# Attention's lag, the place of its normalisation, the first layer norm's steps, the mixture's tiles and the first x buffers, in an eight-core encoder layer

## The edit

- The normalisation of P by the inverse sum moves from VectorE (four `tensor_scalar` a unit) to ScalarE (four `activation` Copy with a scale). VectorE keeps the reciprocal.
- At step t the scores are those of unit t-5 (LAG = 5), not t-8. The steps after the 64th are 64 to 72, not 64 to 75, and stand behind pw units 1, 3, 5, 7 and out units 0 to 4.
- The first layer norm leaves steps 5 to 7: chunk c has its first VectorE part in step 6 + 2c, its ScalarE part in the next and its second VectorE part in the one after. Its tiles move into two slots of the weight ring, its scratch tiles are its own, and the later weight loads wait for the store of its result.
- The mixture's tile of 16 rows is cut into mixC (conv) and mixM (attention), with a load and a semaphore each.
- The first four x blocks have a buffer each, the first weight loads are placed anew, and the squares of x blocks 1 and 3 are summed on VectorE.
- The residual buffers rotate by n % 3 from the start.

```diff
@@ -55,6 +59,11 @@
     return 4 if j == 0 else 6 + 4 * j
+LAG = 5
 def stat_pairs(t):
...
@@ -62,9 +71,16 @@
-LN0_STEP = {5: (0, 1), 6: (2, 3, 4), 7: (5, 6, 7)}
-TAIL_PW = {1: 64, 4: 65, 7: 66}
-TAIL_OUT = {1: 67, 3: 68, 5: 69, 7: 70, 9: 71, 11: 72, 12: 73, 13: 74}
+LN0_FIRST = 6
+TAIL_PW = {1: 64, 3: 65, 5: 66, 7: 67}
+TAIL_OUT = {0: 68, 1: 69, 2: 70, 3: 71, 4: 72}
+def ln0_chunk(t):
+    c, odd = divmod(t - LN0_FIRST, 2)
+    return c if 0 <= c < 8 and not odd else None
 def unit(n):
...
@@ -87,13 +103,14 @@
         o.extend([("ht", n, 0), ("ht", n, 1)])
     def attention(t, part):
-        if part == 0 and 8 <= t < 72:
-            o.extend([("sc", t - 8, hh) for hh in range(4)])
+        n = t - LAG
+        if part == 0 and 0 <= n < 64:
+            o.extend([("sc", n, hh) for hh in range(4)])
         if part == 1:
-            if 10 <= t < 74:
-                o.extend([("pt", t - 10, 0), ("pt", t - 10, 1)])
-            if 11 <= t < 75:
-                o.append(("pv", t - 11))
+            if 2 <= n < 66:
+                o.extend([("pt", n - 2, 0), ("pt", n - 2, 1)])
+            if 3 <= n < 67:
+                o.append(("pv", n - 3))
     def stats(j, cs):
...
@@ -307,18 +324,23 @@
         P = [at(f"P{i}", Z + 80928 + 3136 * i, [128, 4, 392], BF16) for i in range(2)]
         maskb = at("maskb", Z + 87200, [128, 3, 384], F32)
-        hcp = at("hcp", Z + 32768, [128, 8, 512], BF16)
+        L0 = RING_BASE + 2 * 8192
+        hcp = at("hcp", L0, [128, 8, 512], BF16)
...
+        tt0 = at("ttl", L0 + 12288, [128, 512], F32)
+        th0 = at("thl", L0 + 14336, [128, 512], F32)
         hc = [at("hc0", HT_BASE, [128, 8, 512], BF16), at("hc1", Z + 40960, [128, 8, 512], BF16)]
-        mixT = [at("mixT0", HT_BASE + 16384, [128, 16, 512], BF16), at("mixT1", Z + 24576, [128, 16, 512], BF16)]
+        mixC = [at("mixC0", HT_BASE + 8192, [128, 8, 512], BF16), at("mixC1", Z + 24576, [128, 8, 512], BF16)]
+        mixM = [at("mixM0", HT_BASE + 16384, [128, 8, 512], BF16), at("mixM1", Z + 32768, [128, 8, 512], BF16)]
         r = [at(f"r{i}", Z + (8192, 16384, 74752)[i], [128, D], F32) for i in range(3)]
...
@@ -416,6 +440,12 @@
             return (hcp, lnm0, lnr0, lnv0, sq0) if j == 0 else (hc[j % 2], lnm1, lnr1, lnv1, sq1)
+        def x_home(n):
+            if n < 4:
+                return xin4[n], xin_in[n], 16
+            return xin[n % 2], xin_in[n % 2], 16 * (n // 2)
         def wait_slot_free(e, L):
...
@@ -427,10 +457,12 @@
             def load_x(n):
                 if n < 34:
-                    if n >= 2:
+                    if n >= 6:
                         e.wait_ge(xn_done, n - 1)
+                    elif n >= 4:
+                        e.wait_ge(xn_done, n - 3)
                     row = 128 * FRONT[n]
-                    e.dma_start(out=xin[n % 2][:, :], in_=xs[row:row + 128, :]).then_inc(xin_in[n % 2], 16)
+                    e.dma_start(out=x_home(n)[0][:, :], in_=xs[row:row + 128, :]).then_inc(x_home(n)[1], 16)
             def load_cs0(j):
...
@@ -509,21 +541,31 @@
                     e.wait_ge(pe_unit, unit_value[("pw", j - 2, 7)])
                 e.dma_start(out=hc[j % 2][:, :, :], in_=hc_d[j, :, :, :]).then_inc(hc_in[j % 2], 16)
-            def load_mix(j):
+            def load_mixc(j):
+                if j >= NT:
+                    return
+                if j == 0:
+                    e.wait_ge(pe_unit, unit_value[("ag", 55)])
+                    e.wait_ge(cg_out[0], 128)
+                    e.wait_ge(cg_out[1], 128)
+                elif j == 1:
+                    e.wait_ge(pe_unit, unit_value[("sc", 63, 3)])
+                else:
+                    e.wait_ge(pe_unit, unit_value[("out", j - 2, 15)])
+                e.dma_start(out=mixC[j % 2][:, :, :], in_=cg_d[j, :, :, :]).then_inc(mixc_in[j % 2], 16)
+            def load_mixm(j):
                 if j >= NT:
                     return
                 if j == 0:
                     e.wait_ge(pe_unit, unit_value[("ag", 63)])
-                    e.wait_ge(cg_out[0], 128)
-                    e.wait_ge(cg_out[1], 128)
                 elif j == 1:
                     e.wait_ge(ogate_done, 64)
                 else:
                     e.wait_ge(pe_unit, unit_value[("out", j - 2, 15)])
-                e.dma_start(out=mixT[j % 2][:, 0:8, :], in_=cg_d[j, :, :, :]).then_inc(mix_in[j % 2], 16)
                 e.wait_ge(mix_out[0], 16 * (j + 1))
                 e.wait_ge(mix_out[1], 16 * (j + 1))
-                e.dma_start(out=mixT[j % 2][:, 8:16, :], in_=mx_d[j, :, :, :]).then_inc(mix_in[j % 2], 16)
+                e.dma_start(out=mixM[j % 2][:, :, :], in_=mx_d[j, :, :, :]).then_inc(mixm_in[j % 2], 16)
             def load_r(n):
...
@@ -550,16 +592,19 @@
             e.dma_start(out=cv[:, :], in_=cvec_d).then_inc(const_in, 16)
             load_x(1)
+            load_x(2)
+            load_x(3)
             load_cs0(0)
+            load_x(4)
+            load_x(5)
             e.dma_start(out=csh[:, :, 0:128], in_=cs_d[:, :, 0:128]).then_inc(csh_in, 16)
             e.dma_start(out=csh[:, :, 128:256], in_=cs_d[:, :, STREAM - 128:STREAM]).then_inc(csh_in, 16)
-            for n in range(4):
-                load_x(n + 2)
-            load_cs0(1)
-            store_ht(0)
             for j, s in W0_ORDER:
                 for n in fronts(j, s):
                     load_x(n + 2)
+                if (j, s) == (0, 7):
+                    load_cs0(1)
+                    store_ht(0)
                 if s == 0:
...
@@ -627,31 +674,32 @@
                     else:
                         load_hc(0)
-                if t == 8:
+                        load_mixc(0)
+                    if j >= 2:
+                        load_win(j)
+                if t == LN0_FIRST + 18:
                     e.wait_ge(ln_done, 8)
                     e.dma_start(out=hc_d[0, :, :, :], in_=hcp[:, :, :]).then_inc(hcp_out, 16)
                 mix_of_step(t)
-                if s == 3 and j >= 2:
-                    load_win(j)
                 if s == 7:
                     load_cs2(j + 2)
-            load_mix(0)
+            load_mixm(0)
             load_hc(1)
             load_r(0)
+            for oc in range(8):
+                if oc in TAIL_PW:
+                    mix_of_step(TAIL_PW[oc])
             for j in range(NT):
                 for f in range(16):
                     n = 4 * j + f // 4 - 1
-                    if j == 0 and f == 14:
-                        mix_of_step(75)
-                        load_mix(1)
-                        load_r(4)
+                    if j == 0 and f == 5:
+                        load_r(2)
+                        load_mixc(1)
+                        load_mixm(1)
                     if f % 4 == 1 and n >= 0:
                         store_y(n)
-                        if n < 2:
-                            load_r(n + 2)
-                        else:
-                            load_r(n + 3)
+                        load_r(n + 3)
                     if j == 0 and f in TAIL_OUT:
...
@@ -702,8 +751,13 @@
             for n in range(4):
                 rms_pow(n)
-                if n > 0:
-                    load_w(n - 1)
+                if n == 1:
+                    e.wait_ge(xin_in[2], 16)
+                    load_w(0)
+                if n == 2:
+                    e.wait_ge(xin_in[3], 16)
+                    load_w(1)
+            load_w(2)
             for j, s in W0_ORDER:
...
@@ -738,7 +792,7 @@
                 spread(j + 2)
                 load_tc(j + 4)
-            e.wait_ge(pe_unit, unit_value[("q", 16)])
+            e.wait_ge(hcp_out, 16)
             for L in range(22, NSLOT):
...
@@ -867,11 +922,12 @@
                 if f == 0:
                     e.wait_ge(pw_done, 8 * j + 8)
-                    e.wait_ge(mix_in[j % 2], 32 * (j // 2 + 1))
                 for kh in range(2):
+                    if f == 0 and kh == 1:
+                        e.wait_ge(mixm_in[j % 2], 16 * (j // 2 + 1))
                     w8 = weights(24 + 2 * cg + kh)[:, :].rearrange("p (k c) -> p k c", k=8)
                     for k in range(8):
-                        ins = e.matmul(pb[:, :], lhsT=mixT[j % 2][:, 8 * kh + k, blk * 128:blk * 128 + 128], rhs=w8[:, k, :], start=(kh == 0 and k == 0), stop=(kh == 1 and k == 7))
+                        ins = e.matmul(pb[:, :], lhsT=(mixC, mixM)[kh][j % 2][:, k, blk * 128:blk * 128 + 128], rhs=w8[:, k, :], start=(kh == 0 and k == 0), stop=(kh == 1 and k == 7))
                 ins.then_inc(pe_unit, 1)
...
@@ -936,12 +992,14 @@
         def _(e):
             def rms_scale(n):
-                e.wait_ge(xin_in[n % 2], 16 * (n // 2 + 1))
+                xb, landed, v = x_home(n)
+                e.wait_ge(landed, v)
                 if n >= 2:
                     e.wait_ge(pe_unit, unit_value[("ht", n - 2, 1)])
```

(160 more changed lines are left out.)

2 lines of the change are left out of this document (1 added, 1 removed).

## The computation

```python
def mixer_layer(x, norm_g, w_in, w_dw, b_dw, ln_g, ln_b, w_pw, sink, w_out):
    h = rms_norm(x, norm_g)
    z = h @ w_in                                   # 2048 -> 3*1024 + 2*1024 + 2*256
    c_val, c_glu, c_gate, q, k, v, a_gate = split(z)
    q, k = apply_rope(q), apply_rope(k)            # 8 query heads, 2 kv heads, of 128
    conv = silu(layer_norm(depthwise31(c_val * sigmoid(c_glu)) + b_dw)) @ w_pw
    conv_out = conv * silu(c_gate)
    attn_out = banded_sink_attention(q, k, v, sink) * silu(a_gate)   # |key - query| <= 128
    return x + concat([conv_out, attn_out]) @ w_out

def encoder(x, ...):
    return rms_norm(mixer_layer(x, ...), final_norm_g)
```

## Baseline

| what | value |
|---|---|
| time, median of 3 runs | 2189.29 us (2187.53 to 2556.67) |
| profiled execution: its own time | 2186.71 us |
| profiled execution: span of the slowest core | 2184.2 us (all cores 2170.6 to 2184.2) |
| granted TensorE clock, mean of each core | 0.980 to 0.981 of full speed |
| busy: TensorE matmul | 2039.7 us, 93% |
| busy: VectorE | 1338.7 us, 61% |
| busy: ScalarE | 860.1 us, 39% |
| busy: GpSimd | 135.8 us, 6% |

### Profiler output for the unedited kernel

How to read it: one execution, slowest core, us unless ns; L and a number is a source line. 1 busy time by engine, 2 the same in 40 slices (tenths; PEclk the granted TensorE clock), 3 DMA queues, 4 the chain that set the end, 5 groups by cost and what they waited for, 6 DMA issues and landing times.

```text
span 2184.2 us, 33920 instructions; the slowest of 8 cores (2170.6 to 2184.2 us)
## 1 busy us (share of the span) xinstructions
PE 2039.7 (93%) x11168; PEld 1008.4 (46%) x11168; DVE 1338.7 (61%) x2080; ACT 860.1 (39%) x1604; POOL 135.8 (6%) x201
## 2 busy tenths in 40 slices
PE   3899999999999999997999999996768999999998
PEld 1554555455455555543444444443323444444443
DVE  2445455455545555558989999996572755675563
ACT  3432322322311111145666666664352543454331
POOL 0000000000041222000000000000000000000000
PEclk9999999999999999999999999998889999999999
DMA  8862333233296786621320212156114344434433
GB/s 201 204 169 96 111 128 120 88 129 122 77 189 192 203 236 209 166 102 68 97 83 26 82 67 75 35 123 162 49 68 183 136 154 174 174 135 154 174 116 135
DMA packets 63495, 284.53 MB, mean 130 GB/s; under 512 B 6240, under 2 KB 27744, under 8 KB 39136
## 3 DMA queue, kind: packets, MB, share of 16 engines
q1 hardware_dynamic: 57568, 244.62, 31.4%
q0 software_dynamic: 5760, 37.75, 9.8%
HBM read 230.18 MB, written 89.92 MB: 147 GB/s over the span
## 4 chain that ended last, share of the span: by engine, by line
PE 78%; DVE 9%; ACT 5%; DMA 4%; issue 3%; POOL 1%; DVEq 0%; ACTq 0%; SPq 0%; POOLq 0%
PE bank L775 43%; PE bank L874 19%; PE bank L862 4%; PE bank L784 2%; DVE S L1143 2%; ACT xn L944 2%; PE bank L822 2%; PE bank L830 2%; PE bank L812 2%; DMA mixT<-mx_d 1%; DVE mx L1205 1%; PE bank L767 1%; DVE sc L1202 1%; DMA xin<-xs 1%; PE bank L803 1%
## 5 line engine op out<-in xcount | busy, mean ns | idle before, releaser
L775 PE MATMUL bank<-hT,ws 128*128 128x512 bf16 x5376 | 1201.0, 380 | 6.4 <-DVE tt L1113 2.7
L775 PEld LDWEIGHTS bank<-hT,ws 128*128 128x128 bf16 x5376 | 521.3, 98 | 615.5 <-issue 15.9
L874 PE MATMUL bank<-ws,mixT 128*128 128x512 bf16 x2048 | 456.9, 384 | 3.6 <-DVE mixT L1277 3.6
L963 ACT ACTIVATE th<-bank 128x512 f32<-128x512 f32 x200 | 115.9, 580 | 532.9 <-PE bank L775 521.0
L874 PEld LDWEIGHTS bank<-ws,mixT 128*128 128x128 bf16 x2048 | 202.7, 99 | 253.7 <-issue 18.5
L1020 ACT ACTIVATE junk<-r 128x512 bf16<-128x512 f32 x128 | 80.1, 626 | 330.9 <-DVE r L1288 304.1
L1124 DVE SCALAR_TENSOR_TENSOR hst<-th,bank 128x512 bf16<-128x512 f32 x64 | 44.0, 688 | 226.6 <-ACT th L963 226.6
L1288 DVE TENSOR_TENSOR r<-r,bank 128x512 f32<-128x512 f32 x128 | 87.1, 684 | 145.0 <-PE bank L874 144.1
L974 ACT ACTIVATE P<-sc,nm 128x385 bf16<-128x385 f32 x256 | 154.8, 610 | 10.5 <-DVE nm L1207 9.2
L1143 DVE STREAM_TRANSPOSE S<-hst 128x512 bf16<-128x512 bf16 (+1 forms) x64 | 153.0, 2391 | 0.8
L957 ACT ACTIVATE th<-bank 64x512 f32<-64x512 f32 (+1 forms) x82 | 48.3, 590 | 226.2 <-PE bank L775 213.2
(11 more groups left out here) (93 smaller groups left out, 1778.7 us busy)
## 6 DMA issues: line engine op xcount, KB each, us to landing
xin<-xs SPq DMA_DIRECT2D x34, 1024.0 KB, 5.1
ws<-wsl POOLq DMA_DIRECT2D x32, 1024.0 KB, 13.3
hT<-ht_d SPq DMA_DIRECT2D x16, 2048.0 KB, 12.3
r<-xs SPq DMA_DIRECT2D x32, 1024.0 KB, 5.5
y<-r SPq DMA_DIRECT2D x32, 1024.0 KB, 3.9
ht_d<-hT SPq DMA_DIRECT2D x8, 2048.0 KB, 7.4
hx_d<-S SPq DMA_DIRECT2D x64, 136.0 KB, 1.8
hx<-hx_d SPq DMA_DIRECT2D x8, 1088.0 KB, 8.0
```

The lines of the kernel that those rows point to most:

```text
L775: ins = e.matmul(pb[:, 0:n], lhsT=w3[:, k, col:col + 128], rhs=src[:, k, t0:t0 + n], start=(k == 0), stop=(k == 15))
L874: ins = e.matmul(pb[:, :], lhsT=mixT[j % 2][:, 8 * kh + k, blk * 128:blk * 128 + 128], rhs=w8[:, k, :], start=(kh == 0 and k == 0), stop=( ...
L963: e.activation(out=t[:, 0:n], in_=banks[bank_of[key]][:, c0:c0 + n], func=AF.Tanh, scale=0.5).then_inc(done, 1)
```

## Measured

The kernel now needs 0.51% more time.

| what | before | changed |
|---|---|---|
| undisturbed executions, measured together | 2186.9 to 2189.3 us | 2198.5 to 2200.0 us |
| profiled execution: its own time | 2186.71 us | 2199.04 us |
| span of the slowest core | 2184.2 us | 2197.5 us |
| TensorE matmul busy | 2039.7 us | 2050.8 us |
| VectorE busy | 1338.7 us | 1282.4 us |

The changed kernel is 0.5% slower: ratio 1.0051, 95% interval 1.0031 to 1.0071.

The account below looks back on a forecast made before the run. TensorE was taken to bound the kernel, busy 2,040 of 2,184 us; gains of 40 (drain), 13 (layer norm) and 6 (start) made 59 us off 2189, so 2130 us, range 2100 to 2166.

Parts of the forecast that it names:

- the steady steps keep TensorE's pace: Attention steps of 9.05 us: ScalarE's work rises to 7.7 us, VectorE's falls from 8.2 to 7.0, so TensorE isn't held up.
- somewhat cheaper: ScalarE's four normalisations a step: each below the 0.610 us Exp over as many columns, together adding about 2.0 us.
- The drain: End of the attention, 1498 to 1655 us: nine steps for twelve and no 16.57 us mixture wait win 40 of 74 us.
- The layer norm: First layer norm, 980 to 1040 us: eight chunks spread over sixteen steps cost no wait, winning 13 us.
- The start: Kernel start, 40.0 us of waits for normalised x: four buffers bring the first projection some 8 us forward, counted as 6.
- The rest of the sum: Whole kernel: gains of 40 us, 13 us and 6 us made 59 us, taken from 2189.
- The way to slower that was named: Attention steps: ScalarE's waits for each projection don't overlap, steps take 10.5 us, 59 steps lose 86 us: 2216 us; slower 0.04.
- the price: On ScalarE: 5.7 us of work a step becomes 7.7, or 8.3 in steps sharing the layer norm, under 9.05.

## Afterwards

### Why the prediction was wrong

**Main cause.** The change moved the normalisation of P to ScalarE, between the copies of transposed P and the half copies of the next q head. There it closed a circle of waits over two engines, each of which runs its own program in order: VectorE's reciprocal, four normalisations (2.14 us), two q copies (1.2 us), VectorE's rope (2.1 us), masks and maximum (4.1 us), and the next reciprocal. With the gaps between them the circle takes 9.90 us, and TensorE's own work in a step 8.9 us. With the copy of the sink logits in every fourth step, steps averaged 10.08 us where they had taken 9.00, and the 64 steps of the third pass took 631.7 us instead of 565.9. With the normalisation put back on VectorE and all else of the change kept, the kernel took 2118.43 us, against 2199 for the changed kernel and 2187 to 2189 for the one before; between these two runs of the change, 64.2 us lie in the 64 steps and 16.8 in the drain of the attention behind them. The moved normalisation alone, in the kernel before, cost 73 us (2260.43 us).

**The step that failed: "the steady steps keep TensorE's pace".** The prediction added up each engine's busy time in a step, 7.7 us for ScalarE and 7.0 for VectorE, and found both under a step of 9.05. The sums were nearly right: 200 us held 153.74 us of ScalarE's work and 143.92 of VectorE's, which at 19.8 steps is 7.7 and 7.3 us (the four multiplies that VectorE gave up had overlapped and cost it 1.01 us together, not four times 0.316). The conclusion was wrong, since an engine below its capacity still sets the pace if the next piece of its work waits for something that waits for this one. Two experiments show that it is order and not load. Three needless copies a step ahead of the normalisation, 27 us more of ScalarE's time in 200 us, changed nothing (2198.48 us). And with the q copies moved ahead of the normalisation, and a second tile for the masked scores in 32 units, those steps took 8.94 us with the same work on ScalarE, and the kernel 2151.47 us.

**It wasn't one circle but two.** With only the q copies moved ahead of the normalisation, the gain was 17 us (2181.77 us), and steps still averaged 9.89 us, now as 8.9, 10.1, 8.9 and 11.6 us in turn. The exponentials stand behind the normalisation too, the masks of the next unit wait for them because there is one tile of masked scores, and TensorE's banks wait for the masks. With only a second tile of masked scores, and the old order, some 5 us were gained (2193.75 us, one execution). With the normalisation on ScalarE, only both together brought TensorE's pace back. My first account, by which moving the q copies was the whole remedy, was therefore half right: the first circle exists, and beneath it lay a second, which cost nearly as much on average though it did not hold up every step.

**The normalisation was mis-sized as well, but that isn't the cause.** I put it at "somewhat cheaper" than the exponential's 610 ns; one takes 605 ns, and four back to back 2.14 us, where VectorE needed 1.01. For its duration the Trainium skill, page "ScalarE: Activation LUTs", section "What ACT_TABLE_LOAD costs", gives 186 ns plus 0.833 ns an element, and 93 ns for each operand that is a column of one value a partition; for 384 elements and one such operand that makes an estimate of 599 ns, and the trace agrees with 605. The section "Rules for kernel authors" of the same page of the Trainium skill sends multiplies to VectorE, up to about three times faster in bfloat16; between these two traces it is 2.1 times for the four of a unit.

**The drain: nine steps instead of twelve and no wait for the mixture, 40 of 74 us.** This held. The one wait of 16.57 us, in which TensorE stood until both halves of the mixture's tile had landed and the gates on VectorE behind them had run, shrank to 2.04 us:

```profile
1556.77 0.49 PE L866 MATMUL bank<-kwin,qT 128*128 128x384 bf16 x2 [2.04 <-DVE ag L1266]
```

From the first pointwise unit to the second tile's first output unit took 185.0 us before, 143.1 in the changed kernel (-41.9) and 126.3 with the normalisation on VectorE (-58.7). Some 6 us of each are only moved, the work of three attention units that now lies in the 64 steps (about 2 us each: scores 0.65, transposes 0.67, values 0.65). So the drain gave 36 us here, and 53 without the slower normalisation in it.

**The layer norm: spread over sixteen steps, its chunks cost no wait, 13 us.** This did not hold. The two VectorE instructions of a chunk's first part stand between the maximum and the next reciprocal, inside the circle, and lengthen it by their 1.3 us. Steps with a chunk took 11.2 us, or 11.9 with the sinks' copy in them too, where their neighbours took 9.9 (each row is the negated maximum, once a step):

```profile
1031.73 0.17 DVE L1287 TENSOR_SCALAR nm<-mx 128x4 f32<-128x4 f32 x1
1043.67 0.17 DVE L1287 TENSOR_SCALAR nm<-mx 128x4 f32<-128x4 f32 x1
1053.56 0.17 DVE L1287 TENSOR_SCALAR nm<-mx 128x4 f32<-128x4 f32 x1
1064.78 0.17 DVE L1287 TENSOR_SCALAR nm<-mx 128x4 f32<-128x4 f32 x1
```

With the normalisation on VectorE a step with a chunk and its neighbour take 19.05 us together, 9.5 each, so spreading still costs there about half a microsecond a step. The 64 steps then took 567.5 us against 565.9 with three units of attention more, 6 us of work: 4 us gained, where 13 were forecast. No run spread the layer norm alone.

**The start, with four x buffers: 6 us.** Somewhat more came: the first projection started at 33.6 us instead of 45.7, and 9.8 us were left at the third pass, or 7.3 in the run with the normalisation on VectorE. The two programs are the same up to there, so 2.5 us of this is scatter between executions. No run parts the buffers from the newly placed weight loads and the squares on VectorE.

**The rest of the sum came out near, in part by luck.** With the normalisation on VectorE the kernel took 69 us less than the one before, 2118 against 2187.6, where the sum said 59. In the two traces, whose spans differ by 65 us, the drain gave 53 where 40 were forecast, the layer norm and the rest of the 64 steps 4 where 13 were, and the start 7: two misses that offset each other.

**The way to slower that was named** put the danger on the right engine but on another wait: ScalarE's waits for each projection of TensorE, at 10.5 us a step. In the changed kernel ScalarE waited for VectorE's reciprocal (46.7 us of 200), and the steps took 10.1 us. That the price was near is therefore luck. It got almost no chance, because no circle was followed through the two programs.

### What to carry to other kernels

Busy sums say whether work fits an engine, not whether it fits a pipeline. When an instruction moves to another in-order engine, follow each circle of waits through it: instruction, what stands behind it on its engine, who waits for that, what stands behind it there, until the same instruction of the next step is reached. If the sum exceeds the bottleneck's step, the pace is lost though every engine idles. A tile with one buffer closes such circles as well, and they can lie one beneath the other, as here: look for a second when the first is cut.

### What the runs showed that was not expected

- The engine mix with more slack was the slower one. VectorE at 91% and ScalarE at 63% of the steady stretch kept TensorE 99% busy (198.17 of 200 us); VectorE at 72% and ScalarE at 77% left it at 90% (180.93). The Trainium skill, page "Perfetto Trace Analysis", section "Identifying the Most-Contended Engine", says to optimise the engine with the highest occupancy first. Here that is TensorE, busy with matmuls for 93% of the span, so these runs don't contradict it, but the next in occupancy was no guide: relieving VectorE, the fullest beside TensorE, is what the moved normalisation did, and it cost 80 us.
- Three needless copies in each of 38 steps, 27 us more of ScalarE's work in 200 us, made no measurable change (ratio to the kernel before 1.0049 against 1.0051): ScalarE's wait for the reciprocal shrank from 46.7 to 14.0 us and absorbed them.
- Four multiplies of 128x384 bfloat16 by a column of scales took 1.01 us on VectorE and 2.14 us on ScalarE.
